# A two-layer encoder on one core: the first scale's modulation piece summed on TensorE, weight loads ahead of modulation loads, attention's divisions one pair later, and the modulation steps spread anew

## The edit

- **Low projection.** Piece 4 (the first quarter of the first scale) is no longer multiplied on DVE: `first_on_pe` sums it on PE in 16 matmuls with one column each, ahead of the first transpose. DVE makes seven pieces in the order 0, 1, 5, 2, 6, 3, 7. Piece 0's steps stand two by two between the four inverses of x's norm. In each pair the rest of the weights now stands ahead of `first_finish`, and the steps of the next pair's first piece stand around the two rests of h (three, three and two steps), with the whole of its second piece last. On PE `first_reduce(j + 1)` moves from t = 3 to t = 0 of k = 2j + 1, and 9 of the 36 last matmuls no longer wait for the last block of h.
- **Up projections.** DVE makes 4, 4, 4, 4, 12 and 12 steps in the six chunks (pieces 8 to 12), ahead of the rotation in each chunk; pieces are summed after chunks 6, 8 and 9. SP issues a piece's load only behind chunks 8, 10 and 11 and at the end, so that chunks 6 to 8 have no piece's load between them.
- **Attention.** One step a pair instead of two (pieces 13 and 14). The divisions of a pair stand behind the peaks of the next; PE turns p - 2 and values p - 3, ACT copies p - 2; there are six probability buffers; the scaling of the peaks and the reciprocals are one instruction for a pair. The heads' rests stand one pair later.
- **Output projection.** Pieces 15 to 19 are made here: 15 and 16 in i = 0, 17 in i = 1, 18 and 19 in i = 2; the last is summed after (i, t) = (3, 2). The gate's factor moves behind the finish of piece 11.

Unchanged lines are cut to those beside a change.

```diff
@@ -214,9 +214,11 @@
-ADA_UP, ADA_ATT = range(8, 12), range(12, 16)
-ADA_OUT = [[16, 17], [18], [19], []]
-ADA_REDUCE = {(0, 0): 12, (0, 1): 13, (0, 2): 14, (0, 3): 15, (1, 1): 16, (1, 3): 17, (2, 3): 18, (3, 1): 19}
+ADA_DVE = [m for m in ADA_ORDER if m != PAIRS]
+UP_STEPS, ADA_UP, ADA_ATT = (4, 4, 4, 4, 12, 12), {2: 8, 4: 9, 5: 10}, range(13, 15)
+ADA_OUT = [[15, 16], [17], [18, 19], []]
+ADA_REDUCE = {(0, 0): 11, (0, 1): 12, (0, 2): 13, (0, 3): 14, (1, 1): 15, (1, 3): 16, (2, 1): 17, (3, 1): 18, (3, 2): 19}
 ADA_MLP = 20
...
@@ -236,10 +238,12 @@
-        if m % PAIRS == PAIRS - 1:
-            sp.wait_ge(first_step, KD * (1 + m // PAIRS))
+        if m == PAIRS - 1:
+            sp.wait_ge(first_step, KD)
+        elif m == 2 * PAIRS - 1:
+            sp.wait_ge(first_reduced, 1)
     elif m < ADA_FIRST + 2:
-        sp.wait_ge(first_step, KD * (m - 1))
+        sp.wait_ge(first_step, KD * (m - 2))
     else:
...
@@ -249,21 +253,32 @@
-def first_multiply(dve, m):
+def first_multiply(dve, m, part=range(KD)):
     acc, raw = first_acc[m], ada_slots[ada_slot(m)]
-    at = KD * ADA_ORDER.index(m)
-    dve.wait_ge(ada_loaded[ada_slot(m)], 16 if m % PAIRS < PAIRS - 1 else 32)
-    dve.tensor_scalar(acc, raw[:, 0], c_act[:, 0:1], None, ALU.mult).then_inc(first_step, 1)
-    for k in range(1, KD):
-        dve.wait_ge(first_step, at + k)
-        dve.scalar_tensor_tensor(acc, raw[:, k], c_act[:, k:k + 1], acc, ALU.mult, ALU.add).then_inc(first_step, 1)
+    at = KD * ADA_DVE.index(m)
+    for k in part:
+        if k == 0:
+            dve.wait_ge(ada_loaded[ada_slot(m)], 16 if m % PAIRS < PAIRS - 1 else 32)
+            dve.tensor_scalar(acc, raw[:, 0], c_act[:, 0:1], None, ALU.mult).then_inc(first_step, 1)
+        else:
+            dve.wait_ge(first_step, at + k)
+            dve.scalar_tensor_tensor(acc, raw[:, k], c_act[:, k:k + 1], acc, ALU.mult, ALU.add).then_inc(first_step, 1)
+def first_on_pe(pe):
+    raw = ada_slots[ada_slot(PAIRS)]
+    pe.wait_ge(ada_loaded[ada_slot(PAIRS)], 16)
+    for i in range(2):
+        at = 2 * PAIRS + i
+        for k in range(KD):
+            pe.matmul(mod_bank[:, at:at + 1], raw[:, k, P * i:P * i + P], c_act[:, k:k + 1],
+                      start=k == 0, stop=k == KD - 1)
 def first_reduce(pe, j):
-    pe.wait_ge(first_step, 2 * KD * (j + 1))
+    pe.wait_ge(first_step, KD * (2 * j + 1))
     if j:
         pe.wait_ge(ada_done, 2 * j)
-    for m in (j, PAIRS + j):
+    for m in (j, PAIRS + j) if j else (0,):
         for i in range(2):
...
@@ -577,8 +592,10 @@
             load_weights(sp, n + 2, src_of(n + 2))
-            if n - N_UQ < len(ADA_UP):
+            if n - N_UQ in ADA_UP:
                 load_ada(sp, ADA_UP[n - N_UQ] + 2)
+        for m in (13, 14):
+            load_ada(sp, m)
...
@@ -609,6 +626,7 @@
+        first_on_pe(pe)
         turn_x(pe, 0, 0, turn_bank)
...
@@ -617,15 +635,19 @@
                 for t in range(6):
-                    if k % 2 and t == 3:
+                    if k % 2 and t == 0:
                         first_reduce(pe, j + 1)
...
         pe.wait_ge(w_lo_ready, PAIRS)
+        pe.wait_ge(h_lo_ready, KD - 1)
+        for t in range(3):
+            low_product(KD - 2, t)
         pe.wait_ge(h_lo_ready, KD)
         for t in range(6):
-            for k in (KD - 2, KD - 1):
+            for k in (KD - 2, KD - 1)[t < 3:]:
                 last = low_product(k, t)
...
@@ -676,8 +698,8 @@
                     last.then_inc(tile_done, 1)
-            if 0 < n - N_UQ <= len(ADA_UP):
-                ada_reduce(pe, ADA_UP[n - N_UQ - 1])
+            if n - N_UQ in ADA_UP:
+                ada_reduce(pe, ADA_UP[n - N_UQ])
...
@@ -784,17 +806,23 @@
-        for t in range(TT - 1):
+        for t in range(TT):
+            first_multiply(dve, 0, range(2 * t, 2 * t + 2))
             inverse_x(dve, 0, t)
         for j in range(PAIRS):
-            first_multiply(dve, j)
-            if j == 0:
-                inverse_x(dve, 0, TT - 1)
-            first_multiply(dve, PAIRS + j)
+            rest_weights(dve, j)
             first_finish(dve, j)
-            rest_weights(dve, j)
+            more = j + 1 < PAIRS
+            if more:
+                first_multiply(dve, j + 1, range(3))
             rest_x(2 * j)
+            if more:
+                first_multiply(dve, j + 1, range(3, 6))
             rest_x(2 * j + 1)
+            if more:
+                first_multiply(dve, j + 1, range(6, KD))
+                first_multiply(dve, PAIRS + j + 1)
         rest_weights(dve, N_UQ)
...
@@ -820,17 +848,18 @@
                 rest_weights(dve, n + 1)
+            at = sum(UP_STEPS[:n - N_UQ])
+            for step_at in range(at, at + UP_STEPS[n - N_UQ]):
+                ada_multiply(dve, ADA_FIRST + step_at // KD, part=(step_at % KD,))
             if n < N_UKV:
...
                 rope_dve(dve, up_bank(n, 2)[:], q_rope[:, n - N_UQ], n - N_UQ + 1)
-            if n - N_UQ < len(ADA_UP):
-                ada_multiply(dve, ADA_UP[n - N_UQ])
             if n == N_UQ:
...
                     dve.tensor_tensor(low_lo[:, t], low_kv[:, t - KQ], low_hi[:, t].bitcast(F32), ALU.subtract).then_inc(low_rest, 1)
-            elif n - N_UQ <= len(ADA_UP):
-                ada_finish(dve, ADA_UP[n - N_UQ - 1])
+            if n - N_UQ in ADA_UP:
+                ada_finish(dve, ADA_UP[n - N_UQ])
 h_stack.close()
...
@@ -841,9 +870,9 @@
-    prob = [sb(st, f"prob{i}", [P, SEQ]) for i in range(4)]
+    prob = [sb(st, f"prob{i}", [P, SEQ]) for i in range(6)]
     prob_t = [sb(st, f"prob_t{i}", [P, SEQ]) for i in range(3)]
-    stat = [sb(st, f"stat{i}", [P, 4]) for i in range(4)]
+    stat = [sb(st, f"stat{i}", [P, 8]) for i in range(3)]
     scores_ready, peak, bias_ready, exp_done = sem("scores_ready"), sem("peak"), sem("bias_ready"), sem("exp_done")
...
@@ -879,7 +908,7 @@
             for j in range(b + 1):
-                last = pe.transpose(bank[2 + i % 2][:, P * j:P * j + P], prob[i % 4][:, P * j:P * j + P], ident)
+                last = pe.transpose(bank[2 + i % 2][:, P * j:P * j + P], prob[i % 6][:, P * j:P * j + P], ident)
             last.then_inc(turned, 1)
...
@@ -892,35 +921,41 @@
-        for pair in range(N // 2 + 2):
+        for pair in range(N // 2 + 3):
             if pair < N // 2:
                 scores(pair)
-            for i in (2 * pair - 2, 2 * pair - 1):
+            for i in (2 * pair - 4, 2 * pair - 3):
                 if 0 <= i < N:
                     turn(i)
-            for i in (2 * pair - 4, 2 * pair - 3):
+            for i in (2 * pair - 6, 2 * pair - 5):
                 if 0 <= i:
...
     def _(dve):
-        def row_peak(i):
-            s, b = stat[i % 4], items[i][1]
-            dve.wait_ge(scores_ready, i + 1)
-            dve.memset(score_bank[i % 4][0:CHUNK, P * b + CHUNK:P * b + P], MASKED).then_inc(hidden, 1)
-            dve.wait_ge(hidden, i + 1)
-            dve.reduce_max(s[:, 0:1], score_bank[i % 4][:, 0:P * (b + 1)], AX.X).then_inc(peak, 1)
-            dve.wait_ge(peak, i + 1)
-            dve.tensor_scalar(s[:, 1:2], s[:, 0:1], q_rms[:, 2 * TT + b:2 * TT + b + 1], None, ALU.mult).then_inc(bias_ready, 1)
-        def divide(i):
-            s, p = stat[i % 4], prob[i % 4][:, 0:P * (items[i][1] + 1)]
-            dve.wait_ge(exp_done, i + 1)
-            dve.reciprocal(s[:, 3:4], s[:, 2:3]).then_inc(inv_ready, 1)
-            dve.wait_ge(inv_ready, i + 1)
-            dve.tensor_scalar(p, p, s[:, 3:4], None, ALU.mult).then_inc(prob_ready, 1)
+        def row_peaks(pair):
+            s, b = stat[pair % 3], items[2 * pair][1]
+            for i in (2 * pair, 2 * pair + 1):
+                dve.wait_ge(scores_ready, i + 1)
+                dve.memset(score_bank[i % 4][0:CHUNK, P * b + CHUNK:P * b + P], MASKED).then_inc(hidden, 1)
+                dve.wait_ge(hidden, i + 1)
+                if pair >= 3 and i % 2 == 0:
+                    dve.wait_ge(prob_ready, 2 * pair - 4)
+                dve.reduce_max(s[:, i % 2:i % 2 + 1], score_bank[i % 4][:, 0:P * (b + 1)], AX.X).then_inc(peak, 1)
+            dve.wait_ge(peak, 2 * pair + 2)
+            dve.tensor_scalar(s[:, 2:4], s[:, 0:2], q_rms[:, 2 * TT + b:2 * TT + b + 1], None,
+                              ALU.mult).then_inc(bias_ready, 1)
+        def divide(pair):
+            s = stat[pair % 3]
+            dve.wait_ge(exp_done, 2 * pair + 2)
+            dve.reciprocal(s[:, 6:8], s[:, 4:6]).then_inc(inv_ready, 1)
+            dve.wait_ge(inv_ready, pair + 1)
+            for i in (2 * pair, 2 * pair + 1):
+                p = prob[i % 6][:, 0:P * (items[i][1] + 1)]
+                dve.tensor_scalar(p, p, s[:, 6 + i % 2:7 + i % 2], None, ALU.mult).then_inc(prob_ready, 1)
...
@@ -928,15 +963,15 @@
         for i in range(0, N, 2):
-            if i >= ROUND and i % ROUND == 4:
+            if i >= ROUND and i % ROUND == 6:
                 rest_of_head(2 * (i // ROUND - 1))
                 rest_of_head(2 * (i // ROUND - 1) + 1)
-            row_peak(i)
```

(32 more changed lines are left out.)

## What the kernel has to compute

```python
c_act = jax.nn.silu(c)
for i in range(DEPTH):
    mod = c_act @ ada_w[i] + ada_b[i]              # (1, 6 * 1024)
    sh_m, sc_m, gt_m, sh_f, sc_f, gt_f = split(mod, 6)
    h = rms_norm(x, sandwich_g[i, 0]) * (1 + sc_m) + sh_m
    y = mla_mixer(h, ...) if i % 2 == 0 else gdn_mixer(h, ...)
    x = x + gt_m * rms_norm(y, sandwich_g[i, 1])
    h = rms_norm(x, sandwich_g[i, 2]) * (1 + sc_f) + sh_f
    y = jnp.square(jax.nn.relu(h @ ffn_w1[i])) @ ffn_w2[i]
    x = x + gt_f * rms_norm(y, sandwich_g[i, 3])

def mla_mixer(h, ...):
    c_q, c_kv, k_rope = split(h @ w_in, [384, 640])
    q = rms_norm(c_q) @ w_uq                       # 8 heads x (128 + 64)
    kv = rms_norm(c_kv) @ w_ukv                    # 8 heads x (128 + 128)
    # by block of 128 queries: p = softmax(mask(q k * scale)); o = p @ v
    return o @ w_o
```

## The kernel as it stood

| | |
|---|---|
| median of 3 runs | 1451.82 us (1446.99 to 1452.21) |
| the profiled execution | 1448.29 us, span 1446.5 us |
| busy share of the span | PE 93%, PE's weight loads 76%, DVE 57%, ACT 38% |
| mean granted TensorE clock | 0.971 of full speed |
| transferred | 167.85 MB, 116 GB/s |

### One profiled run, no edit

How to read it: one execution, slowest core, us unless ns; L and a number is a source line. 1 busy time by engine, 2 the same in 40 slices (tenths; PEclk the granted TensorE clock), 3 DMA queues, 4 the chain that set the end, 5 groups by cost and what they waited for, 6 DMA issues and landing times. The chain is left out here.

```text
span 1446.5 us, 17140 instructions
## 1 busy us (share of the span) xinstructions
PE 1349.6 (93%) x6555; PEld 1094.9 (76%) x6555; DVE 829.5 (57%) x1393; ACT 553.1 (38%) x770; POOL 37.5 (3%) x45
## 2 busy tenths in 40 slices
PE   2797888889999999997999999999979999999998
PEld 1675666678888888886788888888768888888886
DVE  6748585867777777755566864432554344343445
ACT  5354553463131231336667611132464123132332
POOL 0000000000000000000001310002000000000000
PEclk9988999989999999998999989999999999999999
DMA  9326211636555556422423222203113322333221
GB/s 322 116 65 196 82 59 58 204 98 209 188 175 175 174 194 202 155 88 61 143 84 120 80 73 69 82 30 117 59 59 94 110 88 87 93 101 96 87 87 59
DMA packets 151619, 167.85 MB, mean 116 GB/s; under 512 B 22766, under 2 KB 125052, under 8 KB 151292
## 3 DMA queue, kind: packets, MB, share of 16 engines
q1 hardware_dynamic: 146476, 164.26, 35.0%
q10 hardware_dynamic: 5072, 2.62, 0.6%
HBM read 157.96 MB, written 8.91 MB: 115 GB/s over the span
## 5 line engine op out<-in xcount | busy, mean ns | idle before, releaser
L158 DVE TENSOR_TENSOR w_lo<-w_raw,w_hi 128x2048 fp32r<-128x2048 f32 (+2 forms) x98 | 219.1, 2236 | 172.9 <-ACT w_hi L153 172.9
L153 ACT ACTIVATE w_hi<-w_raw 128x2048 fp32r<-128x2048 f32 (+2 forms) x98 | 182.2, 1859 | 274.2 <-PE bank L165 242.5
L163 PE MATMUL bank<-h_hi_mlp,w_lo 128*128 128x512 f32 x512 | 205.6, 402 | 2.2 <-DVE h_lo_mlp L485 2.2
L163 PE MATMUL bank<-w_hi,mlp_u_lo 128*128 128x512 f32 x512 | 204.3, 399 | 0.0
L165 PE MATMUL bank<-h_hi_mlp,w_hi 128*128 128x512 f32 x512 | 203.1, 397 | 0.0
L164 PE MATMUL bank<-h_lo_mlp,w_hi 128*128 128x512 f32 x512 | 203.0, 397 | 0.0
L165 PE MATMUL bank<-w_hi,mlp_u_hi 128*128 128x512 f32 x512 | 203.0, 396 | 0.0
L164 PE MATMUL bank<-w_lo,mlp_u_hi 128*128 128x512 f32 x512 | 202.9, 396 | 0.0
L297 DVE SCALAR_TENSOR_TENSOR ada_acc<-ada_raw,c_act,ada_acc 128x256 f32<-128x256 f32 x280 | 135.7, 485 | 9.6
L1205 ACT ACTIVATE mlp_relu<-bank 128x512 f32<-128x512 f32 x64 | 38.1, 595 | 220.0 <-PE bank L165 220.0
L163 PEld LDWEIGHTS bank<-h_hi_mlp,w_lo 128*128 128x128 f32 x512 | 96.7, 189 | 25.6 <-DVE h_lo_mlp L485 3.4
(11 more groups left out here) (320 smaller groups left out, 1964.2 us busy)
## 6 DMA issues: line engine op xcount, KB each, us to landing
w_raw<-in_ffn_w SPq DMA_DIRECT2D x64, 1024.0 KB, 5.4
ada_raw<-in_ada_w SPq DMA_DIRECT2D x44, 1024.0 KB, 5.2
w_raw<-in_gdn_w_in SPq DMA_DIRECT2D x16, 1024.0 KB, 6.0
w_raw<-in_mla_w_o SPq DMA_DIRECT2D x4, 1024.0 KB, 7.6
w_raw<-in_gdn_w_o SPq DMA_DIRECT2D x4, 1024.0 KB, 5.0
w_raw<-in_mla_w_in SPq DMA_DIRECT2D x4, 640.0 KB, 7.0
x<-in_x ACTq DMA_DIRECT2D x4, 512.0 KB, 7.7
v_tok<-in_ada_w SPq DMA_DIRECT2D x2, 1024.0 KB, 10.8
```

The source lines that it names most:

```text
L153: act.activation(w_hi[n % 2][:, 0:size[n]], w_raw[n % 2][:, 0:size[n]], ACT.Copy).then_inc(w_hi_ready, 1)
L158: dve.tensor_tensor(w_lo[n % 2][:, 0:size[n]], w_raw[n % 2][:, 0:size[n]], w_hi[n % 2][:, 0:size[n]].bitcast(F32), ALU.subtract).then_inc( ...
L163: pe.matmul(ps, s_lo, m_hi, start=first, stop=False)
```

## Expected

PE bounds the whole, but in the edited stages DVE's steps, queued loads and hand-overs hold it up. Gains 8.8 + 10.2 + 9.0 less 2.2 make 25.8: 1448.29 to 1422.5, forecast 1424 towards the median, range 1413 to 1435.

## Timing with the edit

Run time went down by 1.6%.

The changed kernel took 1425.62 us (median of four runs, 1424.84 to 1430.51) against 1451.91 for the kernel before (four runs beside them, 1446.99 to 1452.21): a ratio of 0.9837, interval 0.9819 to 0.9855. The forecast was 1424. The profiled execution was the longest of the four: 1430.51 us, span 1428.6, 17.9 us under the span of before. That median lies above the forecast's range (1413 to 1435), so that the first set met the forecast partly by luck. Where the 12 us most likely lie is told at the end.

A forecast was written before the change was run, and what follows sets the result against it.

The forecast's parts named there:

- The total: Whole kernel: stage terms sum to 25.8 us gained, giving 1422.5 for the profiled execution; 1424 forecast as the median.
- The low projection, up to reduce 3: Low projection: coefficients at 28.15, reduces at 37.4, 50.1, 65.5, clock low in both remaining cycles; stage gain 8.8 us.
- more low clock: Rival: a third clock drop in the low projection (2.8 us) and one in the up projections (1.9): 1429; chance 0.10.
- The rule drawn on there: Low projection: a wait in each turn of a matmul loop can lower PE's clock anew, taken as 2.8 us a cycle.
- What was said to give the gain there: Low projection: DVE holds all up; piece 4 on PE removes 3.97 us there, first coefficients 1.4 us earlier.
- The up projections: Up projections: with no piece's load between them chunks 6 and 7 land early; 63.0 falls to 52.8 us, gain 10.2.
- Attention is the step that failed: Attention: DVE saves 5.0 us a round, PE becomes the bound, rounds fall from 17.3 to 15.75; gain 9.0 us.
- two waits remain: Attention: per round PE waits 0.6 us for a division and 0.65 for ACT's late copy needed by the values.
- The forecast's own sign of being wrong: Attention: rounds above 16.5 us in the profile would show the account wrong.
- attention stays bound by hand-overs: Rival: longer pipeline adds waits between ACT's copies, PE and DVE; rounds 16.8 or more, gain about 4, 1429; chance 0.14.
- The output projection: Output projection: piece 19 is summed a tile later and the serial chain behind it has no slack; loss 2.2 us.

The follow-up runs named there:

- att_undone: Changed kernel with attention's divisions, pipeline depth and buffers as before the change, only one step a pair kept: median 1431.14 us, attention 68.1.
- load_order: Changed kernel with SP issuing piece 10's load ahead of chunk 7's weights again: median 1445.44 us, up projections 59.9.
- reduce_t3: Changed kernel with PE's sum of the next pair's pieces back at t = 3 of the odd k: median 1416.27 us, low projection 79.1.
- piece4_dve: Changed kernel with piece 4 multiplied on DVE again, behind the four inverses: median 1427.48 us, low projection 90.7.
- combined_rest: Changed kernel with early attention copies, sum at t = 3, pieces 18 and 19 summed earlier, MLP's first rest of weights moved into the MLP: median 1416.96 us.

## Looking back

### Why the prediction came out right, and what failed in it

- **The total** (1424 against 1425.62) is in good part luck. In the profiles the edited stages give 13.3 us (6.5 + 9.9 - 0.8 - 2.4, rounded) for the 25.8 of the forecast, and 4.5 more come from a stretch that nobody edited. So the profiled execution fell 8.0 us short of its own forecast (1430.51 for 1422.5). The median came near because the other three executions were 4 to 6 us shorter than the profiled one, and because the forecast stood 1.5 above the sum. In the changed kernel's second profile the edited stages give 17.7, and the median of that set, 1437.64, is outside the range.
- **The low projection, up to reduce 3**: first coefficients at 27.64 (forecast 28.15), reduces at 37.30, 50.35 and 66.38 (37.4, 50.1, 65.5), PE idle 2.65 (2.6) and the clock low behind both, as taken. The end came at 89.2 and not at 86.9. What is new is a further stretch at the low level in the last block, from 80.71 to 84.57: six matmuls at 0.43 for 0.23, 1.2 us, and a sum at 1.16 for 0.81. In kernels without it the stage ends at 87.7 or 87.8 (att_undone, load_order). The rival "more low clock" had priced a third drop at 2.8.
- **The rule drawn on there**, "TensorE: Matmul & The Clock Gate", "HAM oscillation", of the Trainium skill, that a wait in each turn of a loop can cost the clock in each turn: the trace agrees in both cycles, and reduce_t3 shows what it was worth, a stage at clock 1.00 for 0.92 (0.96 to 1.00 in the four kernels with that place). The prediction counted the waits as a price of the edit and did not ask whether the reduce had to be moved at all.
- **What was said to give the gain there** was half of it wrong: summing piece 4 on PE is worth nothing (piece4_dve), since ACT's rounding of chunk 0 ends last.
- **The up projections**: 9.9 for 10.2, with the waits forecast as 2.0 and 0.8 measured as 1.60 and 0.96 and no low clock. load_order shows that the place of the load was the larger part. The forecast's terms as listed add to 51.6 and not 51.8, which changes nothing.
- **Attention is the step that failed**: forecast -9.0, measured +0.8 and -3.6. The forecast held that "two waits remain", 0.6 us for the division and 0.65 for a copy. It listed the copy as late only for the values. `turn(i)` too waits for the copy of the pair before it, since the turned bank must be empty, and that copy stood in ACT's queue behind exponentials whose peaks stood in DVE's behind the heads' rests: a wait of 1.8 to 3.4 us each round, and in some rounds the clock's fall behind it. The forecast's own sign of being wrong, rounds above 16.5, came true in both profiles. With that order mended the forecast's own figures hold or are bettered: rounds of 15.3 for 15.75, a stage of 64.8 for 67.6. The rival "attention stays bound by hand-overs" had the cause and gave a gain of 4, which the second profile shows (3.6), and the first does not (-0.8). It had a chance of 0.14 and deserved more, with the change of pipeline depth adding a copy to each path.
- **The output projection**: 2.4 for 2.2, by the path named. That the chain has no slack is right at its start; combined_rest shows a second chain beside it, of the weights' rest, that ends at the same time.

### What to carry to other kernels

When a pipeline is made a stage deeper, write down for each in-order queue not only what an instruction waits for but what stands ahead of it there: here a copy that was ready sat behind exponentials of another pair, and moving two lines (and one more buffer) was worth 8.2 to 12.6 us where the deeper pipeline by itself lost 4.9 or more. Where PE waits for another engine at a fixed point of a loop, put the wait where the most of its other work still lies ahead of it; a wait of 2.65 us, with the ten matmuls and the sums at the low clock behind it, cost about twice its length (5.1 us by the last reduce in reduce_t3). And read an edit from its own stage, and the stage from more than one profile: executions of one program differ here by 12 us, by what the profiles show mostly in a stage that no edit touches, and the same attention program took 72.9 to 77.4.
